# Releasing the slot of a stage's last weight tile at its last product, in six places

**Profiler page.** The page is one execution under the profiler, slowest core; times in us unless marked ns, Lnnn a source line. Parts: engine busy times, 40 slices in busy tenths (PEclk is TensorE's granted clock), DMA queues, the critical chain, the costliest instruction groups (busy, mean ns, idle before and its releaser), DMA issues. The chain is left out here.

```text
span 3623.7 us, 45543 instructions
## 1 busy us (share of the span) xinstructions
PE 3465.4 (96%) x15768; PEld 2739.6 (76%) x15768; DVE 1774.1 (49%) x3022; ACT 753.1 (21%) x1292; POOL 1947.1 (54%) x1172
## 2 busy tenths in 40 slices
PE   8988999999999999999999788899999999899998
PEld 4635788888888888888888555688867889578886
DVE  1043167859495757777775333432132846432205
ACT  2122122211221211111111332322021332232103
POOL 3403565555555466666666422466655653366664
PEclk9998999999999999999999979999999999899999
DMA  4431233535445485556554101223322210122332
GB/s 176 147 119 47 82 127 114 217 124 182 155 139 193 136 291 194 191 188 196 199 189 151 58 29 35 70 98 98 99 76 81 93 36 7 52 87 93 98 101 67
DMA packets 141137, 438.20 MB, mean 121 GB/s; under 512 B 13568, under 2 KB 13696, under 8 KB 136832
## 3 DMA queue, kind: packets, MB, share of 16 engines
q1 hardware_dynamic: 82512, 301.62, 24.9%
q10 hardware_dynamic: 58544, 135.55, 10.7%
HBM read 367.91 MB, written 69.21 MB: 121 GB/s over the span
## 5 line engine op out<-in xcount | busy, mean ns | idle before, releaser
L1786 POOL TENSOR_SCALAR whi<-ring 128x1024 fp32r<-128x1024 f32 x519 | 564.3, 1087 | 1572.9 <-issue 942.1
L1788 POOL TENSOR_TENSOR wlo<-ring,whi 128x1024 fp32r<-128x1024 f32 x519 | 1312.3, 2529 | 43.4
L364 PE MATMUL ps<-norm_hi,whi 128*128 128x512 f32 x1304 | 556.8, 427 | 14.2 <-DVE norm_lo L1215 13.0
L366 PE MATMUL ps<-norm_hi,wlo 128*128 128x512 f32 x1304 | 512.6, 393 | 0.0
L365 PE MATMUL ps<-norm_lo,whi 128*128 128x512 f32 x1304 | 511.0, 392 | 0.0
L364 PE MATMUL ps<-mixed_hi,whi 128*128 128x512 f32 x1024 | 398.4, 389 | 2.7 <-DVE mixed_lo L1517 2.7
L366 PE MATMUL ps<-mixed_hi,wlo 128*128 128x512 f32 x1024 | 398.3, 389 | 0.0
L365 PE MATMUL ps<-mixed_lo,whi 128*128 128x512 f32 x1024 | 398.3, 389 | 0.0
L1513 DVE TENSOR_TENSOR A<-A 128x512 f32<-128x512 f32 x128 | 355.6, 2778 | 23.6 <-DMA A<-gate_map 22.0
L364 PE MATMUL ps<-mix_hi,whi 128*128 128x512 f32 x768 | 303.6, 395 | 18.8 <-DVE mix_lo L1215 18.8
L365 PE MATMUL ps<-mix_lo,whi 128*128 128x512 f32 x768 | 302.1, 393 | 0.0
(11 more groups left out here) (332 smaller groups left out, 5247.5 us busy)
## 6 DMA issues: line engine op xcount, KB each, us to landing
ring<-stream SPq DMA_DIRECT2D x519, 512.0 KB, 3.3
gelu_map<-A ACTq DMA_DIRECT2D x128, 256.0 KB, 2.0
gate_map<-A ACTq DMA_DIRECT2D x16, 2048.0 KB, 11.8
A<-gelu_map ACTq DMA_DIRECT2D x128, 256.0 KB, 3.3
A<-gate_map ACTq DMA_DIRECT2D x32, 1024.0 KB, 6.2
A<-ada_w SPq DMA_DIRECT2D x12, 2048.0 KB, 8.3
X<-x_in SPq DMA_DIRECT2D x1, 2048.0 KB, 17.7
out<-X SPq DMA_DIRECT2D x8, 256.0 KB, 2.0
```

The costliest lines, as they stand in the source:

```text
L364: first = mm(out_, lh, rh, start=start, stop=False)
L366: return first, mm(out_, ll, rh, start=False, stop=stop)
L1786: g.tensor_scalar(h[:], raw[:], 1.0, 0.0, ALU.mult, ALU.add).then_inc(whi_ready, 1)
L1788: g.tensor_tensor(rest[:], raw[:], h[:].bitcast(F32), ALU.subtract).then_inc(split_ready, 1)
```

**Timings so far.**

| | us |
|---|---|
| median of 3 runs | 3624.57 (3620.28 to 3626.38) |
| profiled execution: time, span | 3625.5, 3623.7 |
| busy: TensorE, VectorE, GpSimd, ScalarE | 3465.4, 1774.1, 1947.1, 753.1 |

**Computes.**

```python
x = x + gate1 * (concat([attn, conv]) @ w_out + b_out)
h2 = modulate(rms_norm(x, norm2_g), shift2, scale2)
q = h2 @ w_query                            # then keys, top-k, experts up and down
x = rms_norm(x + gate2 * peer, final_g)
down = x @ w_dqkv                           # latent attention; its output goes through w_o
x = layer_norm(ALPHA * x + o @ w_o, ...)    # second layer: hgrn_o in place of w_o
x = layer_norm(ALPHA * x + (silu(x @ g) * (x @ u)) @ w_down, ...)
x = x + sigmoid(x @ ple_gate) * (p @ ple_proj)
```

**Change tried.** A new helper on TensorE waits for a stage's last product and then raises `tiles_started` itself; it is called after `w_out`, `w_o`, `ple_proj0`, `ple_proj1` and `hgrn_o`, and the same is written out after the experts' down products (there after the waits for four residuals and for all eight sums). In the stage that follows, the first matmul no longer raises it: the first two products of those stages (`RELEASED`) are taken out of the loop, and the loop starts at 1.

```diff
--- before.py
+++ after.py
@@ -345,6 +345,7 @@
         spread_halves = A[0:32, PQ:PQ + 2, :].rearrange("p a (j m) -> p (a j) m", m=P)
         SCALED = NSQ
         PACKED = {"heads": pick_halves, "hgrn": pick_plane}
+        RELEASED = ("w_query", "dqkv", "ffn_in0", "ple_gate0", "ffn_in1", "ple_gate1")
         RES = {"w_out": 0, "peer": 8, "mla": 16, "ffn0": 24, "ple0": 32, "hgrn": 40, "ffn1": 48, "ple1": 56}
         WIN_ORDER = (0, 2, 1, 3)
         UNITS = 8
@@ -391,7 +392,7 @@
                 body = max(SPLIT, 2 * pad // 8)
                 per = body * 8 // pad
 
-                def some(t0, p0, i, np_, eased={}):
+                def some(t0, p0, i, np_, eased={}, released=False):
                     for q in range(np_):
                         p = p0 + q
                         pe.wait_ge(bank_free, i * per + eased.get(p, p + 1))
@@ -404,7 +405,7 @@
                                 pe.wait_ge(lo_ready, SPL[operand] + b + 1)
                             begun, last = three(ps[:, p % 2, :], (wh, wl), (hi(operand, b), lo(operand, b)), b == 0,
                                                 b == kb - 1)
-                            if w == 0:
+                            if w == 0 and not (q == 0 and released):
                                 begun.then_inc(tiles_started, 1)
                         last.then_inc(product_ready, 1)
                 loops = n // per
@@ -426,14 +427,20 @@
                     mean(KC - 2)
                     mean(KC - 1).then_inc(mean_ready, 1)
                 elif loops > 1:
-                    if p0 in EASED:
-                        some(t0, p0, 0, per, EASED)
-                    with pe.Fori(int(p0 in EASED), loops) as i:
+                    peel = p0 in EASED or name in RELEASED
+                    if peel:
+                        some(t0, p0, 0, per, EASED, name in RELEASED)
+                    with pe.Fori(int(peel), loops) as i:
                         some(t0, p0, i, per)
                     if n > loops * per:
                         some(t0 + loops * body, p0 + loops * per, 0, n - loops * per)
                 else:
                     some(t0, p0, 0, n, EASED)
+
+            def release(last):
+
+                pe.wait_ge(product_ready, last)
+                pe.sem_inc(tiles_started, 1)
 
             def sums(name):
 
@@ -559,6 +566,7 @@
             spread("heads")
             pe.wait_ge(ada_ready, 6)
             linear("w_out", "mix")
+            release(PROD["w_out"] + 8)
             sums("norm2")
             linear("w_query", "norm2")
 
@@ -661,6 +669,8 @@
                 expert_down(4, i)
             expert_down(NKEY - 4)
             pe.wait_ge(residual_ready, RES["peer"] + 4)
+            pe.wait_ge(sums_ready, KC)
+            pe.sem_inc(tiles_started, 1)
             sums("final")
 
 
@@ -706,6 +716,7 @@
                                   A[:, MPT[m % 2] + g, kb * P:(kb + 1) * P], start=kb == 0, stop=kb == n)
                 last.then_inc(o_ready, 1)
             linear("w_o", "o_mla", mean_of="mla")
+            release(PROD["w_o"] + 8)
             sums("mix0")
 
             def ple_products(i, q0, q1):
@@ -730,6 +741,7 @@
                 ple_products(i, 1, 2)
                 sums(f"ffn{i}")
                 ple_products(i, 2, 8)
+                release(PROD[f"ple_proj{i}"] + 8)
                 linear(f"ple_gate{i}", f"ffn{i}")
 
             ffn_and_ple(0)
@@ -804,6 +816,7 @@
             sums("hgrn")
             spread("hgrn")
             linear("hgrn_o", "o_hgrn", mean_of="hgrn")
+            release(PROD["hgrn_o"] + 8)
             sums("mix1")
             ffn_and_ple(1)
```

**After the run.** The edit hardly moved the run time (-0.34%).

The changed kernel takes 3614.62 us (median of 11 runs, 3610.00 to 3618.35), the kernel before 3626.16 us in its 11 (3620.28 to 3632.55): 11.5 us less, ratio 0.9966 with a 95% interval of 0.9958 to 0.9974. By the interval that is 9 to 15 us less. The prediction was 3615.5 us.

A forecast was written before the change was run, and what follows sets the result against it. At stage boundaries VectorE bounds the kernel, its normalization chain stretched beside GpSimd's split. 3624.6 us less 9.5 at four boundaries plus 0.4 at the gates gives 3615.5 us, range 3609 to 3622.

The forecast's parts named there:

- Where the split goes: Split moved to where the last stage ends: no stretch of mean subtractions; at w_query its first operation meets the last residual.
- Four places at 2.0 + 3 x 2.5 = 9.5 us: w_query, dqkv, ffn_in0, ffn_in1: up to 2.87 us back each, after deductions about 2.0 + 3 x 2.5 = 9.5 us.
- 0.7 us was taken off at w_query: At w_query: the split's first operation meets the last residual, said to stand on the path; 0.7 us off the gain.
- about 0.4 us was taken off at each place for TensorE: At the four boundaries: gain reduced because TensorE runs at its lower clock after the idle stretch and partly did not wait.
- The two ple gates: At both gates: split moves half a microsecond, meets the same chain, gains nothing; new wait may leave 0.2 us bubble each.
- The sum: Whole kernel: 3624.6 - 9.5 + 0.4 = 3615.5 us.
- The way to the other side: Moved split stretches residual and mean subtraction as much as the low parts; waits and peeled code add theirs: 3626 us.

**Why the prediction was right.**

**The main cause.** In front of w_query, dqkv and the two feed-forwards, normalization is a serial chain on VectorE of scaling and low part for eight blocks, and TensorE's first product waits for each low part. The kernel before split a weight tile on GpSimd beside that chain, which lengthened one scaling from 0.74 to 1.52 us and one low part from 0.74 to 2.83 us, 2.87 us at a place (2.93 us at dqkv, whose low parts take 0.68 us undisturbed). The change moves the split into the gap after the last product, where VectorE waits or reads PSUM. The four places give back 11.0 of the 11.5 us by which the kernel got faster (3626.2 to 3614.6). Shown from two sides: with the loops changed and the slots released as before, the stretched operations were back and the kernel took 3625.7 us against 3627.6 of the kernel before (ratio 0.9997); with all early releases kept and the two GpSimd operations only repeated beside the chain, it took 3629.4 us (ratio 1.0005). With parts of them repeated, in one execution, a place lost 2.13 us for the subtraction, 0.76 us for the first operation, and nothing where neither was repeated.

The operations block rather than share. In front of ffn_in0 in the kernel before, GpSimd's subtraction runs from 2295.89 to 2298.54 and the low part beside it from 2296.27 to 2299.10, so it ends 0.56 us after GpSimd's, little less than a whole undisturbed operation. GpSimd's own operation hardly suffers (2.65 us against a median of 2.40). The Trainium skill has this under "SBUF — State Buffer": by the section "Who interferes with whom" a VectorE instruction with two SBUF inputs contends with a GpSimd instruction that reads SBUF, and one with at most one SBUF input, outside the two-port modes, does not; by "Summary: rules for kernel authors" the second one to issue fully blocks until the first finishes. By that rule, the trace agrees: scaling and low part read two SBUF tensors and are held up, while the mean subtraction, which reads one of its inputs from PSUM, took 4.88 us for eight with GpSimd's subtraction over its start and 4.87 without.

**Where the split goes.** The prediction expected the split, once in the gap, to stretch the last residual at w_query, at a cost in time, and nothing at the other places. In front of both feed-forwards nothing was stretched. At the other two places operations were, none of them on the path: in front of w_query the last residual, from 0.75 to 1.11 us, and a small operation of 128 x 8 elements behind it, from 0.16 to 2.33 us; in front of dqkv a scaling of the rotary table, from 0.48 to 0.85 us.

**Four places at 2.0 + 3 x 2.5 = 9.5 us.** The direction and the mechanism held, and the sum was too small: measured were 2.93 us at w_query, 2.41 at dqkv, and 2.85 at each of the two feed-forwards, 11.0 us. Three terms were too small, and dqkv's was 0.1 too large. Two deductions from the stretch were wrong.

First, 0.7 us was taken off at w_query because the last residual, it said, stands on the path. It does not. The 16 matmuls of the sums, begun on the first squares, outlast it (they start at 345.31, and the reciprocal with which VectorE's part of the norm begins waits for them, at 353.24), and the place gave back 2.93 us.

Second, about 0.4 us was taken off at each place for TensorE, which would run at its lower clock and partly did not wait. (The size follows from 2.5 for 2.87; with it the term of w_query comes to 1.8 and not 2.0.) Measured was nothing: from the end of the eighth low part to the fourth product TensorE took 11.81, 11.74, 11.82 and 11.82 us at the four places before, and 11.75, 11.78, 11.84 and 11.84 us after. The clock itself did change. The granted clock of the stage's first 12 us, PEclk in these stretches of the kernel before and then of the changed one (the first line names the columns; in each fence w_query comes first and ffn_in0 second):

```profile
core 0: us, PE busy (x) PEld busy (x) DVE busy (x) ACT busy (x) POOL busy (x), PEclk, DMA share, GB/s
364.39:376.39 12.00, 9.46 (x22) 6.01 (x23) 11.43 (x13) 4.34 (x6) 3.78 (x2) 0.53 0.14 46
2293.73:2305.73 12.00, 9.11 (x23) 5.25 (x24) 11.42 (x13) 5.58 (x9) 3.77 (x2) 0.71 0.13 44
```
```profile
359.20:371.20 12.00, 11.28 (x35) 7.51 (x36) 8.55 (x13) 4.94 (x7) 1.80 (x2) 0.80 0.01 2
2285.44:2297.44 12.00, 10.92 (x35) 7.15 (x36) 8.55 (x13) 8.44 (x13) 1.79 (x2) 0.85 0.00 0
```

It rose from 0.53 to 0.80 and from 0.71 to 0.85. TensorE reaches its upper level, 2.4 GHz, sooner once it is no longer kept waiting in the middle of the product: the first pair of matmuls under 0.45 us came 11.3 us after the stage's first matmul before and 5.5 us after the change at w_query, 9.5 and 6.1 us at dqkv, 11.1 and 4.0 us at ffn_in1. At ffn_in0 it was 5.8 and 4.2 us, but before the change the matmuls went back to 0.63 us behind that pair. The gain owes nothing to this: in the kernel with the peeled loops and no early release that pair came 11.1 us after the first matmul of ffn_in0, and the place took 39.34 us, as the kernel before with 39.33. While VectorE's chain lasts, the lower clock is fast enough: the three matmuls of a block take 1.28 us from start to start, and VectorE makes a block in 1.32 us (1.27 at dqkv).

**dqkv.** This place gave back 2.41 us, 0.4 to 0.5 us less than the others and than its own stretch of 2.93, which the prediction did not see: it put no cost on TensorE's new wait for the last sums of the down products. Last matmul of the down products and first of the norm's sums, before and after:

```profile
1994.83 0.40 PE L366 MATMUL ps<-mixed_hi,wlo 128*128 128x512 f32 x1
1995.06 7.03 PE L450 MATMUL ps<-A,ones 128*128 128x512 f32 x16
```
```profile
1988.78 0.39 PE L367 MATMUL ps<-mixed_hi,wlo 128*128 128x512 f32 x1
1989.42 7.10 PE L457 MATMUL ps<-A,ones 128*128 128x512 f32 x16 [0.26 <-issue]
```

Before, the sums follow 0.23 us behind; now TensorE waits there until its own last product has ended, and they follow 0.64 us behind. That is 0.41 us of the 0.49 us by which the reciprocal comes later. The runs bear it out. Two kernels leave this wait out, the one with the peeled loops and no early release and the one with early releases at the gates alone: there the sums follow 0.23 us behind and the reciprocal begins 8.02 us after the last product. In the changed kernel and in the two that repeat operations of the split, which all have the wait, it is 0.64 or 0.65 and 8.51 us. With the peeled loops and no early release:

```profile
1993.03 0.40 PE L367 MATMUL ps<-mixed_hi,wlo 128*128 128x512 f32 x1
1993.26 7.03 PE L457 MATMUL ps<-A,ones 128*128 128x512 f32 x16
```

The other five waits stand where TensorE waits for something later anyway, or, at the gates, where VectorE is behind.

**The two ple gates.** Forecast: no gain and a bubble of 0.2 us each, 0.4 us on the sum. No gain was right: with the early release at the gates alone the kernel took 3628.6 us against 3627.6 (ratio 1.0004), and the gates took 59.59 and 60.42 us where the peeled loops without any early release gave 59.57 and 60.46. In the changed kernel the split moved from 0.82 and 0.66 us behind the gate's first matmul to just ahead of it, and still met the chain, which ended 20.8 us after the last sum in every trace. The bubble exists, since TensorE's lead over the kernel before shrinks there by 0.27 us in front of the first gate and 0.67 in front of the second, but the stage then waits for VectorE's chain anyway, so it costs nothing. The 0.4 us should have been 0.

**The sum.** 3624.6 - 9.5 + 0.4 = 3615.5 us; measured 3614.6. The gain was forecast at 9.1 us, with the 0.4 us taken off for the gates, and measured at 11.5, of which 11.0 at the four places. The kernel before ran at 3626.2 us in the runs beside the changed one, 1.6 us above the median that the sum began with. The two misses nearly cancel, so that the time came within 0.9 us is in part luck.

**The way to the other side,** 3626 us by a stretched residual and mean subtraction, did not come: the residual was stretched off the path, and the subtraction not at all.

**What to carry to other kernels.**

Look in the timeline for a link of a serial VectorE chain that takes twice or four times its median, and see what GpSimd does at that moment; if GpSimd's operation has slack, move it by moving what releases it, to where VectorE waits or reads PSUM. What such a move is worth is the stretch of the chain, to be read off the rows, and it is worth nothing where the new place still meets the same chain. Before an operation that gets stretched in the new place is counted as a loss, ask what ends last there; a wait of TensorE for its own last product cost 0.4 us at the one place where it had work ready behind it, and nothing where it waited for something later anyway.

**What was not expected of the hardware.**

- A wait of TensorE in the middle of a product can have a second price in its clock. At the four places behind the other norms it had none between the kernel before and the changed one, though the matmuls came to 0.40 us each only 5.8 to 11.3 us after the stage's first one with the hole of 2.5 us, and 4.0 to 6.1 us after it without. With the split done twice it was 0.3 us at w_query and 0.4 us at dqkv. At the two gates the traces of six kernels differ: VectorE's chain ended 20.8 us after the last sum in all twelve stages. In the four stages whose longest hole was 1.3 to 1.7 us, no matmul behind it took over 0.51 us, and they ended after 59.6 us. In the eight whose longest hole was 2.0 to 2.5 us, six or seven matmuls behind it took 0.6 us or more, and they ended after 60.4 to 60.8 us. In the four, GpSimd's subtraction held up a low part, in the eight a scaling. No run changed the hole alone.
- The part from TensorE's first matmul to the last one of w_out differed by 8 us between six executions (333.7 to 341.6 us), though the kernels differ there in nothing that acts. It was TensorE: busy for 307.0 us with a granted clock of 0.94 in the shortest, and 316.1 us with 0.92 in the longest. Two profiled executions can't be compared by their spans at this size of effect; place by place they agree to 0.1 us in most cells of the table.
